# Order of two kinds of input transfer, and the shape of a DRAM copy, in the first stage of a hybrid decoder layer

## The diff under test

In GpSimd's program each gmlp block from the third on is issued after the following input tile instead of ahead of it: the order block j, tile j+5 becomes tile j+5, block j. The waits of both stay as they are. In SyncE's program the four copies of 512 columns (1024 rows of 2 KB each) become eight copies of 128 rows of 8 KB; they wait for the scans of tiles 2 to 6 and 8 to 10 (counted from one) instead of 4, 5, 9 and 10, five of them ahead of the load of `wgs` and three behind it. The wait for all copies counts 128 instead of 64.

```diff
-            def h1_copy(n, t):
+            def h1_copy(k, t):
 
                 e.wait_ge(l_h, t)
-                e.dma_start(out=h1d[:, n * NT:(n + 1) * NT], in_=xsT[:, OWN0 + n * NT:OWN0 + (n + 1) * NT]).then_inc(h1c, 16)
-
-            h1_copy(0, 4)
-            h1_copy(1, 5)
+                e.dma_start(out=h1d[k * 128:(k + 1) * 128, :], in_=xsT[k * 128:(k + 1) * 128, OWN0:SEQ]).then_inc(h1c, 16)
+
+            for k in range(5):
+                h1_copy(k, k + 2)
             e.wait_ge(l_u, lpos[("K", 3, 0)] + 1)
             e.dma_start(out=wgs, in_=rows(w_in_d[:, 1536:2048])).then_inc(c_wgs, 16)
-            h1_copy(2, 9)
-            h1_copy(3, 10)
+            for k in range(5, KC):
+                h1_copy(k, k + 3)
...
-                if 5 <= t < 12:
-                    xg_tile(t - 4)
+                if t == 5:
+                    xg_tile(1)
+                if 7 <= t < 13:
+                    xg_tile(t - 5)
...
-            e.wait_ge(h1c, 64)
+            e.wait_ge(h1c, 128)
```

## What the kernel has to compute

```python
# SEQ 8192, BATCH 2, D_MODEL 1024, G_WIDTH = R_WIDTH = 512, CHUNK 128
def token_mixer(h, w_in, ...):
    z = h @ w_in
    zu, zv, xr, gr = jnp.split(z, [512, 1024, 1536], axis=-1)
    y_g = gmlp_group(zu, zv, ...)     # gelu(zu) * (causal 128x128 mix per head of layer_norm(gelu(zv)))
    y_r = rglru_group(xr, gr, ...)    # conv of 4 taps, two gates, a scan along the sequence, gelu(gr) * h
    y = jnp.concatenate([rms_norm(y_g, g_out_gmlp), rms_norm(y_r, g_out_lru)], axis=-1)
    return y @ w_out

def reference(x, mem, ...):
    h = x
    y = token_mixer(rms_norm(h, n_pre_mix), w_in, ...)
    h = h + rms_norm(y, n_post_mix)
    y = mem_cross_attention(rms_norm(h, n_pre_x), rms_norm(mem, n_mem), w_q, w_kv, w_o)
    h = h + rms_norm(y, n_post_x)
    y = swiglu(rms_norm(h, n_pre_ffn), w_gate, w_up, w_down)
    return h + rms_norm(y, n_post_ffn)
```

## Baseline

| | |
|---|---|
| time before, median of 3 runs | 1401.41 us (1396.48 to 1481.23) |
| the profiled execution's own time | 1389.7 us, span 1388.2 us |
| busy: PE, ACT, DVE | 1212.9, 743.9, 742.6 us |
| chain that ended last | PE 57%, ACT 16%, DVE 9%, DMA 9%, issue 7%; DMA mem<-xsT alone 5% |
| x tiles, GpSimd's queue (mem<-xsT) | 13 of 1024.0 KB, median 16.7 us to landing |
| gmlp blocks, GpSimd's queue (mem<-xsT) | 8 of 512.0 KB, 11.9 us to landing |
| copies of x (h1d<-xsT), SyncE's queue | 4 of 2048.0 KB, 18.8 us to landing |

### Profiler output for the unedited kernel

The page is one execution under the profiler, slowest core; times in us unless marked ns, Lnnn a source line. Parts: engine busy times, 40 slices in busy tenths (PEclk is TensorE's granted clock), DMA queues, the critical chain, the costliest instruction groups (busy, mean ns, idle before and its releaser), DMA issues.

```text
span 1388.2 us, 22641 instructions; the slowest of 8 cores (1369.2 to 1388.2 us)
## 1 busy us (share of the span) xinstructions
PE 1212.9 (87%) x8697; PEld 840.6 (61%) x8697; DVE 742.6 (53%) x943; ACT 743.9 (54%) x1099; POOL 71.7 (5%) x82
## 2 busy tenths in 40 slices
PE   2878897899999968967779999879999999999995
PEld 0323342344433423535668887668888888888884
DVE  1689894999899767685445656221231313313131
ACT  1667673788777656588647676513242333423322
POOL 1001000000000000001110101100000000000000
PEclk9999998899999989988889999999999999999997
DMA  8375579035764153258785999990101102011000
GB/s 230 120 104 115 72 122 140 12 46 101 112 94 74 15 77 45 33 90 124 130 133 96 165 129 163 128 170 14 62 32 31 62 1 62 2 61 62 1 32 31
DMA packets 89804, 114.31 MB, mean 82 GB/s; under 512 B 2145, under 2 KB 66017, under 8 KB 89698
## 3 DMA queue, kind: packets, MB, share of 16 engines
q0 software_dynamic: 51296, 62.66, 34.3%
q1 hardware_dynamic: 38402, 50.20, 12.9%
HBM read 133.56 MB, written 33.55 MB: 120 GB/s over the span
## 4 chain that ended last, share of the span: by engine, by line
PE 57%; ACT 16%; DVE 9%; DMA 9%; issue 7%; SPq 1%; DVEq 0%; ACTq 0%; POOL 0%; POOLq 0%
ACT mem L950 13%; PE pmem L924 11%; PE pmem L909 10%; PE pmem L906 10%; PE pmem L547 6%; DMA mem<-xsT 5%; PE pmem L541 4%; DMA mem<-w_down 3%; DVE mem L1344 3%; PE pmem L660 3%; DVE mem L1352 2%; PE pmem L510 2%; ACT L950 2%; PE pmem L818 2%; PE pmem L568 2%
## 5 line engine op out<-in xcount | busy, mean ns | idle before, releaser
L950 ACT ACTIVATE mem<-pmem 128x512 f32<-128x512 f32 (+7 forms) x306 | 237.0, 792 | 294.4 <-PE pmem L909 194.2
L1352 DVE SCALAR_TENSOR_TENSOR mem<-mem 128x512 f32<-128x512 f32 (+3 forms) x408 | 290.1, 778 | 134.4 <-ACT mem L950 134.1
L950 ACT ACTIVATE mem<-mem 128x512 f32<-128x512 f32 (+7 forms) x342 | 291.2, 891 | 70.8 <-DVE mem L1352 30.9
L1344 DVE TENSOR_TENSOR mem<-mem 128x1024 f32<-128x1024 f32 (+5 forms) x110 | 168.6, 1565 | 157.0 <-ACT mem L950 127.5
L950 ACT ACTIVATE mem<-pmem,mem 128x256 f32<-128x256 f32 (+1 forms) x288 | 124.3, 506 | 178.7 <-PE pmem L924 117.0
L1344 DVE TENSOR_TENSOR mem<-mem,pmem 128x512 bf16<-128x512 f32 (+1 forms) x96 | 69.6, 731 | 254.0 <-ACT mem L950 245.0
L909 PE MATMUL pmem<-mem 128*128 128x256 bf16 x1408 | 182.5, 273 | 0.0
L906 PE MATMUL pmem<-mem 128*128 128x256 bf16 x1408 | 182.5, 273 | 0.0
L547 PE MATMUL pmem<-mem 128*128 128x512 bf16 x640 | 154.9, 398 | 13.3 <-DVE mem L1344 12.2
L924 PE MATMUL pmem<-mem 128*128 128x256 bf16 x1408 | 158.8, 275 | 7.2 <-DMA mem<-w_down 7.2
L950 ACT ACT_TABLE_LOAD x83 | 106.5, 1283 | 91.1 <-PE pmem L570 45.3
(11 more groups left out here) (81 smaller groups left out, 872.6 us busy)
## 6 DMA issues: line engine op xcount, KB each, us to landing
h1d<-mem POOLq DMA_DIRECT2D x16, 1024.0 KB, 11.5
mem<-h1d SPq DMA_DIRECT2D x16, 1024.0 KB, 7.2
mem<-xsT POOLq DMA_DIRECT2D x13, 1024.0 KB, 16.7
h1d<-xsT SPq DMA_DIRECT2D x4, 2048.0 KB, 18.8
outT<-mem SPq DMA_DIRECT2D x8, 1024.0 KB, 4.1
mem<-xsT SPq DMA_DIRECT2D x6, 1024.0 KB, 20.2
mem<-w_in SPq DMA_DIRECT2D x3, 2048.0 KB, 13.2
mem<-w_gate POOLq DMA_DIRECT2D x8, 704.0 KB, 17.5
```

The costliest lines, as they stand in the source:

```text
L950: return e.activation(out=out, in_=in_, func=func, **kw)
L1344: return e.tensor_tensor(out=out, in0=a, in1=b, op=op)
L1352: return e.scalar_tensor_tensor(out=out, in0=a, scalar=s, in1=b, op0=op0, op1=op1)
```

## On the chip

Faster: a run takes 1.2% less time than it did.

The kernel with the change took 1381.38 us (median of 4 runs, 1379.72 to 1384.71) against 1399.26 us before (median of 4 runs), a ratio of 0.9882 with a 95% interval of 0.9849 to 0.9915: 1.2% or about 16 us faster. Some executions run slower with a lower granted clock on one die or both, and the ratios, like the times that follow, leave them out (of the four before the one at 1481.23 us, so that the median of the others is 1397.10). Timed again later beside the experiments the change took 1383.83 us against 1396.62, ratio 0.9914 (0.9883 to 0.9945).

What follows compares the result with a forecast made beforehand. The prediction held the loop bound mostly by TensorE and the ACT and DVE steps between its units, transfers mattering only where a tile arrives late. From about 1398 us, with 12 us taken as gain, it forecast 1386 us, range 1374 to 1400.

Steps and rivals of the forecast that it cites:

- the place and the size: Wait for tile 7 in the sixteen-tile loop, DVE idle 18.33 us: the change's target, gain taken as 12 us.
- the excess of that loop over one of the next: gmlp issue behind the tile 7 stall waited 47.93 us, one of the next loops 33.47: 14 us bounds the gain.
- the share of the order: Tile 7, no longer behind a waiting gmlp block, goes out about 9 us earlier, at its own condition, 191.74 not 200.87 us.
- a landing 13 us earlier: Tile 7 still queues behind 2 MB of w_kv, beside halved copies; lands near 220 instead of 233.6 us.
- the finer copies add nothing to the chain: The copies of x in SyncE's queue, made finer, were put at no gain on the chain of waits.
- the later blocks' places: In the other loops tiles go out earlier too, but no wait for them is on the chain: no gain.
- the second wait stays: Wait at 478 us for a tile with no gmlp block ahead and no copy beside it: unchanged.
- fill half-idle queues: The two copies moved ahead of tile 5 were said to use half-idle queues, adding nothing to the chain.
- The prediction's way to a slower kernel: Early copies in longer packets hold up tiles 4 to 6, some 8 us each: about 10 us loss, 1408 us.

## Looking back

### Why the prediction was right, and which part of its sum was wrong

**The main cause.** The kernel became faster because less was copied from DRAM to DRAM beside one input tile. Before, input tile 7 (of 16, counted from 0) stood in GpSimd's queue behind a 2 MB load of w_kv, and two copies of 2 MB crossed these two transfers: the first still ran for 5 to 8 us beside w_kv, the second went out 22 us after w_kv's issue, 2 us after w_kv had landed, and ran beside the rest of tile 7. VectorE then waited 18.3 us for that tile on the slowest core, and the loop around it (from one gmlp block's issue to the next) took 47.9 us (median of the cores). With the copies in eight parts of 1 MB and nothing else changed, two of them go out at the same two points, but the first has landed before w_kv is issued; the tile was issued as late as before, the loop took 38.6 us and the kernel 1385.4 us (ratio 0.991). With the old copies moved away from that stretch and the old order of issue, the loop took 35.7 us, as with the whole change (35.4), though the kernel only came down to 1387.8 us, because the moved copies made a later tile late and cost 5.7 us there. With the order of issue alone changed it took 43.8 us, and the kernel 1393.7 us, a ratio of 0.999 that can't be told from none.

**Right: the place and the size.** The prediction put the gain into the wait for tile 7, took 12 us from the excess of that loop over one of the next (14 us), and forecast 1386 us. The loop became 12.5 us shorter, and the kernel took 1381.4 us, and 1383.8 when timed again. The excess of a loop over its undisturbed neighbours bounded the gain well, whichever part of the change brought it. That the bound was filled owes some luck: the part of the change that the prediction counted on filled a third of it by itself, and the part that it put at nothing filled most.

**Wrong: the share of the order.** The prediction led the gain from an issue 9 us earlier: the tile no longer stands behind a gmlp block that waits for TensorE. With the order alone the tile did go out 8.6 us earlier against w_kv (3.45 us behind it instead of 12.04), but landed only 4.5 us earlier (38.3 us after the issue of w_kv instead of 42.8, medians). About half of the head start was spent standing in the queue: w_kv landed 20.0 us after its issue in either order, and with the order alone tile 7 then still took 21.3 us on core 4, where the second copy of 2 MB was issued about 2 us after w_kv had landed. The step that failed is reading the time between an instruction's own condition and its issue as time by which its data come earlier. The prediction did see that the tile queues behind w_kv and that smaller copies would run beside it, and estimated a landing 13 us earlier; the whole change brought 15.4 us on the slowest core (29.3 us after the issue of w_kv instead of 44.7), but mostly by way of the copies.

Two things slowed the tile in the traces. In every run it landed behind w_kv, by 7.8 us at the least. And the copies in SyncE's queue slowed the loads in GpSimd's: with the old order of issue w_kv landed in a median of 20.0 us with the old copies and in 16.6 with none near it, tile 7 in 30.8 and 17.0. The Trainium skill, page "DMA: Bandwidth & Descriptors", section "Queues, rings and completion order", says that each DMA engine goes round between the queues that it has work for. The traces fit this as far as they go; the turns themselves no run here shows.

**Wrong: "the finer copies add nothing to the chain".** They were the larger part: 0.9% alone, with the order as it was. What counts in them is how much is copied at what time, not the rows of 8 KB. Four copies of 2 MB with rows of 8 KB at the old times left the loop at 49.4 us (1400.1 us in all), and the whole change with rows of 2 KB took 1378.0 us, beside 1383.8 us for the change itself. Near tile 7 the small copies go out at the same points as the large ones, so there it is their size that differs; that the rest is copied at other times is what makes them small, and no run separates the two.

**What the order adds.** On top of the finer copies the order took the loop from 38.6 to 35.4 us with rows of 8 KB and from 40.3 to 33.5 us with rows of 2 KB; more than the 4.1 us that it took off beside the old copies in the second case, less in the first. In the whole time the intervals do not fix what this is worth: the change's ratios (0.988 and 0.991) and that of the copies alone (0.991) can't be told apart. Moving only the one block ahead of tile 7 took 1391.2 us (ratio 0.995, interval 0.992 to 0.997) against 1393.7 us for all blocks moved, so the later blocks' places show no gain; the prediction had said that.

**Right: the second wait stays.** The wait for a tile near 470 us, with no gmlp block ahead of it and no copy beside it, was 19.81 us before and 21.32 us after.

**Wrong: the early copies "fill half-idle queues"; the feared loss came, on some cores.** The prediction's way to a slower kernel was that the early copies hold up tiles 4 to 6 and cost about 10 us. They held up tile 5: on the slowest core it landed in 29.0 us instead of 19.1, and VectorE waited 8.62 us for it:

```profile
164.37 2.29 DVE L1346 TENSOR_TENSOR mem<-mem 128x4096 bf16<-128x4096 bf16 x1 [8.62 <-DMA mem<-xsT]
```

In that execution most of the wait was made up: from tile 5's issue to w_kv's the cores took a median of 60.7 us instead of 59.7. But where the tile came later still, the loss stayed. When the change was timed again, tile 5 took 33 to 35 us to land on three cores, the slowest core among them, and these took 66.0 to 68.3 us over the same stretch, against 57.9 to 59.8 before. On core 4 of that execution:

```profile
132.24 0.87 POOL L420 DMA_DIRECT2D mem<-xsT  x1 [5.75 <-PE pmem L549]
...
200.56 0.87 POOL L465 DMA_DIRECT2D mem<-w_kv  x1 [36.55 <-PE pmem L587]
```

```profile
167.73 2.29 DVE L1346 TENSOR_TENSOR mem<-mem 128x4096 bf16<-128x4096 bf16 x1 [14.94 <-DMA mem<-xsT]
```

In the five traces with early copies, 12 of 40 cores had tile 5 landing in more than 30 us, and they took 63.4 to 70.3 us over that stretch; in the five without, no core took more than 60.8. So the change pays back part of its gain there, and since the slowest core sets the time, small copies placed away from tile 5 as well might gain more. No run tried that; the one that moved all copies had them in the old parts of 2 MB.

### What to carry to other kernels

A tile that lands late has to be traced through everything that shares the DMA engines with it, the other queues too: a background copy that nobody waits for cost more here than a badly ordered issue, and moved to another place it slowed the tile there. An earlier issue is worth only what the queue in front of it and the traffic beside it leave, so test the two apart. The excess of one loop over its neighbours is a good bound for such a gain, but it does not say which of the causes pays.

### What the runs showed of the hardware

An earlier issue lengthened a transfer's time to landing by half of what it was advanced: with the order alone tile 7 went out 8.6 us earlier and took a median of 34.9 us to land, against 30.8 before. A DRAM-to-DRAM copy and the loads beside it slowed each other: a copy of 2 MB landed in a median of 25.6 us beside tile 7 and in 9.3 us with no load in flight beside it (the last copy, where the copies were moved behind tile 7's stretch), and tile 7 landed in 30.8 us beside such copies and in 17.0 with none near it. Rows of 8 KB instead of 2 KB made a copy of 1 MB land in 5.1 us instead of 5.9 (the fifth copy, with no tile in flight, medians, old order of issue), but bought the kernel nothing: with the new order and the same schedule it took 1383.8 us with rows of 8 KB and 1378.0 with rows of 2 KB.
